# Causal mask of the attention: a matmul into the scores in place of a multiplication of the exponentials

### What is the reference?

```python
s = jnp.einsum('bqhd,bkhd->bhqk', q_blk, k).astype(jnp.float32) * scale
qpos = i * Q_BLOCK + jnp.arange(Q_BLOCK)
s = jnp.where(qpos[:, None] >= kpos[None, :], s, -jnp.inf)
p = jax.nn.softmax(s, axis=-1).astype(v.dtype)
return jnp.einsum('bhqk,bkhd->bqhd', p, v)
```

### What was edited?

The mask tile gets a ninth block, an identity matrix. VectorE turns the zeros and ones of the other eight into -1e30 and 0 once, ahead of the state-space stage. On the diagonal TensorE adds identity times mask to the first 128 columns of the scores, between the two score matmuls. The 128 multiplications are gone from VectorE, and the second pair of matmuls always waits for the exponential. One small buffer (`sq1b`) moves to another address.

```diff
-    amask = A.alloc([128, 8, 128], BF16)
-    sq1b = A.alloc([128, 1, 512], BF16)
+    amask = A.alloc([128, 9, 128], BF16)
...
+    sq1b = A.alloc([128, 1, 512], BF16)
...
+        pe.wait_ge(*dve_made.ge("amask"))
...
             pe.matmul(p[:, lo:512], lhsT=Kn[:, h, (kb % 16) * 128:(kb % 16 + 1) * 128], rhs=Qn[:, h, lo:512], start=True, stop=False)
+            if kb >= 8 * m:
+                pe.matmul(p[:, lo:lo + 128], lhsT=amask[:, 8, :], rhs=amask[:, kb - 8 * m, :], start=False, stop=False)
             pe.matmul(p[:, lo:512], lhsT=krA[:, kb * 128:(kb + 1) * 128], rhs=Qr[:, h, lo:512], start=False, stop=True).then_inc(
...
-            if kb >= 8 * m:
-                pe.wait_ge(*dve_made.ge("Pm", m, h, kb))
-            else:
-                pe.wait_ge(*act_made.ge("P", m, h, kb))
+            pe.wait_ge(*act_made.ge("P", m, h, kb))
...
     def dve_attn(dve):
-        dve.wait_ge(*dma("amask").ge(0))
         for n, (m, h, kb) in enumerate(UNITS):
-            if kb >= 8 * m:
-                dve.wait_ge(*act_made.ge("P", m, h, kb))
-                cols = slice(q_from(m, kb), q_from(m, kb) + 128)
-                dve.tensor_tensor(out=PT_c[:, n % 6, cols], in0=PT_c[:, n % 6, cols], in1=amask[:, kb - 8 * m, :], op=ALU.mult).then_inc(
-                    *dve_made.inc("Pm", m, h, kb))
...
+
+        dve.wait_ge(*dma("amask").ge(0))
+        dve.tensor_scalar(out=amask[:, 0:8, :], in0=amask[:, 0:8, :], scalar1=-1.0, scalar2=1e30, op0=ALU.add, op1=ALU.mult).then_inc(
+            *dve_made.inc("amask"))
         dve_ssm_udo(dve, 0)
```

More of the change, by code:

```diff
@@ L175, in build @@
     pos_own = din("pos_own", [128, NOWN], I32)
-    amask_d = din("amask", [128, 8, 128])
+    amask_d = din("amask", [128, 9, 128])
     consts_d = din("consts", [128, CONST_N])
@@ L2331, in make_in_maps @@
         qpos = (qg[:, None] * 128 + np.arange(128)[None, :]).reshape(-1)
-        am = np.zeros((128, 8, 128), f32)
+        am = np.zeros((128, 9, 128), f32)
+        am[:, 8, :] = np.eye(128, dtype=f32)
         for a in range(8):
```

### What does the profiler show before the change?

How to read it: one execution, slowest core, us unless ns; L and a number is a source line. 1 busy time by engine, 2 the same in 40 slices (tenths; PEclk the granted TensorE clock), 3 DMA queues, 4 the chain that set the end, 5 groups by cost and what they waited for, 6 DMA issues and landing times.

```text
span 2784.9 us, 35497 instructions; the slowest of 8 cores (2752.7 to 2784.9 us)
## 1 busy us (share of the span) xinstructions
PE 2299.7 (83%) x11828; PEld 1026.1 (37%) x11828; DVE 1073.8 (39%) x2259; ACT 1037.1 (37%) x1560; POOL 125.2 (4%) x156
## 2 busy tenths in 40 slices
PE   3744799999999999999955677877869897997998
PEld 1312343443444344443422443333334343343443
DVE  1577534443434332424238953342243222232211
ACT  2422242323323242333222046765654615426110
POOL 0000010000001000000000002020000000000000
PEclk9887899999999999999986789998989999999987
DMA  9984564655666464654537220024024153242342
GB/s 220 208 189 136 192 158 135 185 142 172 147 190 155 146 196 134 172 155 133 148 97 237 101 77 18 25 46 83 1 69 151 66 177 118 76 149 93 136 140 82
DMA packets 133438, 365.97 MB, mean 131 GB/s; under 512 B 36240, under 2 KB 50832, under 8 KB 129424
## 3 DMA queue, kind: packets, MB, share of 16 engines
q1 hardware_dynamic: 102608, 271.35, 30.4%
q0 software_dynamic: 27712, 76.62, 14.4%
q10 hardware_dynamic: 2944, 15.73, 1.4%
HBM read 341.32 MB, written 84.48 MB: 153 GB/s over the span
## 4 chain that ended last, share of the span: by engine, by line
PE 65%; DVE 15%; ACT 9%; issue 7%; DMA 3%; DVEq 1%; ACTq 0%; POOL 0%; SPq 0%; POOLq 0%
PE pb L621 36%; PE pb L649 17%; PE pb L615 2%; PE pb L905 2%; DVE arena L1307 2%; PE pb L906 2%; PE pb L887 2%; PE pb L888 2%; ACT arena L990 1%; DMA arena<-xT 1%; DMA KnD<-arena 1%; DVE arena L1501 1%; DVE arena L1502 1%; DVE arena L1499 1%; ACT L990 1%
## 5 line engine op out<-in xcount | busy, mean ns | idle before, releaser
L621 PE MATMUL pb<-arena 128*128 128x512 bf16 (+1 forms) x5808 | 1361.4, 395 | 155.5 <-DVE arena L1307 62.6
L621 PEld LDWEIGHTS pb<-arena 128*128 128x128 bf16 (+1 forms) x5808 | 584.5, 102 | 901.1 <-issue 317.5
L649 PE MATMUL pb<-arena 128*128 128x512 bf16 x2112 | 486.8, 385 | 0.0
L1355 DVE TENSOR_TENSOR arena<-pb,arena 128x512 bf16<-128x512 f32 (+1 forms) x264 | 182.3, 690 | 711.1 <-PE pb L621 363.0
L649 PEld LDWEIGHTS pb<-arena 128*128 128x128 bf16 x2112 | 201.2, 99 | 285.7 <-issue 86.6
L990 ACT ACTIVATE arena<-pb 128x512 f32<-128x512 f32 (+1 forms) x264 | 156.4, 596 | 371.7 <-PE pb L621 322.8
L1284 ACT ACTIVATE arena<-pb,arena 128x512 bf16<-128x512 f32 (+3 forms) x320 | 189.5, 619 | 89.1 <-PE pb L888 79.8
L1307 DVE SCALAR_TENSOR_TENSOR arena<-arena 128x512 bf16<-128x512 f32 (+1 forms) x272 | 180.6, 713 | 79.7 <-ACT arena L978 78.0
L1360 DVE SCALAR_TENSOR_TENSOR arena<-pb,arena 128x512 f32<-128x512 f32 x96 | 66.4, 691 | 371.6 <-PE pb L649 370.6
L905 PE MATMUL pb<-arena 128*128 128x512 bf16 (+3 forms) x320 | 118.4, 370 | 90.1 <-DVE arena L1821 47.7
L990 ACT ACT_TABLE_LOAD x84 | 107.8, 1283 | 168.7 <-PE pb L621 166.5
(11 more groups left out here) (204 smaller groups left out, 1570.4 us busy)
## 6 DMA issues: line engine op xcount, KB each, us to landing
arena<-WdB SPq DMA_DIRECT2D x88, 704.0 KB, 5.0
arena<-WgB SPq DMA_DIRECT2D x110, 512.0 KB, 5.4
arena<-WuB SPq DMA_DIRECT2D x110, 512.0 KB, 6.8
arena<-xT SPq DMA_DIRECT2D x8, 2048.0 KB, 13.2
x1D<-arena POOLq DMA_DIRECT2D x8, 1024.0 KB, 10.5
arena<-x1D SPq DMA_DIRECT2D x4, 2048.0 KB, 13.8
outT<-arena POOLq DMA_DIRECT2D x4, 2048.0 KB, 7.5
arena<-ffn_wd POOLq DMA_DIRECT2D x8, 704.0 KB, 8.6
```

The costliest lines, as they stand in the source:

```text
L621: x = pe.matmul(out, lhsT=lhsT, rhs=rhs, start=i == 0, stop=i == n - 1)
L649: x = pe.matmul(po, lhsT=wds[0:fsz(f), s, f, :], rhs=actT[0:fsz(f), f, :], start=f == 0, stop=f == NF - 1)
L1355: dve.tensor_tensor(out=actT[0:fs, f, :], in0=psum[ring.bank("up", p, f)][0:fs, :], in1=silt[0:fs, f % 2, :], op=ALU.mult).then_inc(*dve_m ...
```

### How fast was the old version?

| | before |
|---|---|
| median of 3 runs | 2767.55 us (2765.03 to 2871.15) |
| profiled execution | 2786.5 us, span 2784.9 us |
| TensorE matmul busy | 2299.7 us (83%) |
| VectorE busy | 1073.8 us (39%) |
| ScalarE busy | 1037.1 us (37%) |
| second matmuls of the attention (L905) start | 1637.0 to 2091.3 us of the span |
| of 1635 to 2092 us: TensorE busy, VectorE, ScalarE | 358.1, 150.3, 298.3 us |

### What happened to the run time?

Run time went down by 1.4%.

The changed kernel took 2733.57 us (median of 4 runs, 2719.18 to 2830.35) against 2766.99 us; the ratio is 0.9859 with a 95% interval of 0.9817 to 0.9901, so 1.4% faster, about 39 us. Executions in which the cores of one die took over 1% longer, at a lower clock, than those of the other stand in the medians but are left out of all ratios and single times here, so the 39 us of the ratio are more than the 33 us between the medians. The single times are 2719.2, 2722.6, 2731.9 and 2735.3 us after, 2765.0 to 2767.6 us before.

The account below looks back on a forecast made before the run. The prediction saw TensorE busy for most of the attention, about 455 us, and otherwise waiting, with 47.7 us behind masks as the gain's ceiling. Its sum, 15 - 8 - 1 = 6 us less, gave 2761 us, range 2742 to 2776.

Parts of the forecast that it names:

- The direction and the smallness: Whole kernel: 6 us less; chances 0.94 within 2%, 0.04 faster by over 2%, 0.02 slower by over 2%.
- The ceiling: Attention's diagonal: TensorE's 47.7 us idle in 35 waits ended by the mask multiplication bound the gain, 1.7% of the time.
- The waiting term, 15 us: Attention's diagonal: 11 us from ordinary masks and 9 us from long ones, together 20 us, cut to 15 us for ScalarE.
- an ordinary mask costs its 0.225 us and 0.1 us of signalling: Attention's diagonal: each ordinary mask wait saves its operation plus estimated signalling, about 11 us for 35 waits.
- The long masks: Attention's diagonal: a few masks took up to 3.667 us; three delays of about 3 us each give 9 us more.
- What was given back: Narrow units of the attention, where ScalarE is slower: part of the 20 us is lost again, leaving 15 us.
- The matmuls: Attention on TensorE: 128 added matmuls cost 7 to 14 us if all on the path, free in stalled units; 8 us taken.
- The operation ahead of the state-space stage: VectorE, ahead of the state-space stage: one added operation costs about 1 us.
- The forecast way to a slower kernel: Attention: ScalarE's exponentials set the pace, no wait gets shorter, 14 us of matmuls come on top at lower clock: 2782 us.

### Why was the prediction wrong?

**The main cause.** A mask on VectorE tied TensorE to everything that VectorE's in-order queue and GpSimd were doing. With only that tie put back into the changed kernel (on each diagonal unit VectorE multiplies into a scratch tile, and TensorE waits for that) the attention, from its first score to its last matmul, took 462.2 us against 412.3 us changed and 459.0 us before (medians of the eight cores), and the kernel 1.0022 of before. About half of the tie is the direct wait: with VectorE multiplying but nobody waiting, the attention took 434.5 us. The other half comes with the multiplications alone, in part through their place in the queue ahead of the copies that free TensorE's sums.

**The direction and the smallness were right.** Faster, and within 2%: 1.4%. The forecast was 6 us, the runs show about 39 us, and the stage alone 47 us. In the stage of core 3 TensorE was idle 32.8 us less (15 were forecast) and busy 14.3 us less (8 more were forecast).

**The ceiling was none.** The prediction took the 47.7 us of idle time behind the masks as the most that could be won. That is a bound on waiting, not on time: it left out the clock, a term put at nothing without a reason. That the stage gained 47.1 us, nearly the ceiling, is chance, since 14.3 us of it are not idle time. After a wait of 5.5 us the granted clock was 0.50 for the next 7.5 us, and over the stage it rose from 0.90 to 0.95. The same 1640 matmuls were busy for 361.9 us before and for 343.3 us with the masks simply left out. This missing term, 18.7 us on core 3 and 14.3 to 19.2 us over four cores, is as large as the whole waiting term that the sum had. The Trainium skill, page "TensorE: Matmul & The Clock Gate", section "HAM oscillation — how this bites in real kernels", says that long enough waits between groups of matmuls let the array's clock fall, so that each next group starts cold. The trace agrees, with the 0.50 after the 5.5 us.

**The waiting term, 15 us, was mis-sized, in its ordinary masks.** The step that failed is "an ordinary mask costs its 0.225 us and 0.1 us of signalling", 11 us for all. It priced the operation and not its place in the queue: 31 ordinary waits on core 3 made up 27.7 us, 0.9 us each, as where a mask stood behind three operations of a query projection and TensorE waited 1.76 us. The signalling was about right: the matmul started 0.14 us after that mask's end. Not all of this was to be won, as ScalarE's part of a wait stays. With GpSimd's squares replaced by a memset in both kernels, which takes the longest masks away, TensorE was idle 22.9 us less after the change (87.2 to 64.3 us on core 3), where the prediction had 11 us less 5 us for ScalarE.

**The long masks were sized about rightly as waits, and left out as clock.** They were guessed at three delays of 3 us. Four waits, of 5.84, 5.53, 5.45 and 3.26 us, each beside a GpSimd square of 3.6 us, made 20.1 us, but that includes the exponential: with the squares replaced by a memset in the kernel before, TensorE's idle time fell by 9.9 to 11.7 us (cores 1, 3, 5 and 7). Its busy time fell by 8.6 to 13.7 us beside that, and the attention took 438.1 us in place of 459.0 us (median of the cores). With the same edit in the changed kernel it did not fall (412.3 and 414.6 us); so some 21 of the 47 us come from the collisions. The Trainium skill, page "SBUF — State Buffer", section "Who interferes with whom", says that a VectorE instruction with two inputs in SBUF contends with a GpSimd instruction that reads SBUF and not with one that only writes it. The trace agrees: beside the square the longest mask took 3.67 us, beside the memset three took 0.85 us together, and beside a cast, which reads, one took 1.26 us.

**What was given back was about right.** The prediction let ScalarE take back 5 of 20 us. On core 3 the waits for the exponential grew by 13.9 us (13.0 to 26.9) and those for the denominator by 0.5 us (9.9 to 10.4), of 47.8 us that went: the mechanism holds, at a little under a third.

**VectorE's own time was not in the sum.** The prediction saw VectorE's 128 multiplications only as something that TensorE waits for. Put back with nobody waiting for them they cost 22.2 us (434.5 against 412.3 us), of which 13 go with GpSimd's squares; what the other 9 are was not tried. On core 3 it was 12.4 us idle and 10.7 us busy time of TensorE. Its waits put down to VectorE rose from 14.7 to 29.3 us there, where the copy of a finished head stands behind multiplications that are held up.

**The matmuls were priced too high.** 8 us were taken. The attention of the kernel before with its masks left out and nothing in their place took 411.4 us against 412.3 us with the added matmuls; with TensorE waiting for VectorE again, so that the matmuls come on top of before, it took 3.2 us more than before. They were priced by their distance in a stream, 0.055 us, rightly, but most fall into stretches where TensorE would have waited.

**The operation ahead of the state-space stage**, taken as 1 us, took 0.43 us (1024 columns), after 1.3 us without work.

**The forecast way to a slower kernel**, that ScalarE sets the pace and no wait gets shorter, did not come: ScalarE was busy 298.9 of 412.0 us, and had room.

Left open: the stage gained 47 us and the kernel about 39 us. The lowest times of the two kernels, 2765.0 and 2719.2 us, are 45.9 us apart; the other three times after are 3 to 16 us above the lowest, and what sets that was not tried.

### What carries over to other kernels?

Price a small operation between two engines by the queue that it stands in, not by its duration: take the start of each instance minus the end of what it needs, and look at what its engine did in between. When a change removes long waits of TensorE, add the time that its matmuls lost at the lower clock after each of them; here that was most of the 14 to 19 us by which their busy time fell when the masks were left out. A mask added by a matmul into an accumulation that is open anyway is nearly free where TensorE has waits to hide it in, and it takes an engine out of the loop.

### What did the runs show of the hardware?

A VectorE multiplication of 128 columns, 0.225 us alone, took up to 3.67 us when it started beside a GpSimd square of 2048 columns (3.59 us), and ran at about its usual speed beside a GpSimd memset of the same size (1.80 us; three took 0.85 us). A collision's after-effect on TensorE's clock was as dear as its wait: taking the squares away saved 8.6 to 13.7 us of busy time of the same matmuls, and 9.9 to 11.7 us of idle time (cores 1, 3, 5 and 7).
